# Two attention loops with one step less of lookahead, and the value product ahead of the transposes

### What does this kernel compute?

```python
def one_block(args):                      # MLA: 8 heads, query blocks of 128
    qb, blk = args
    q_idx, k_idx = block_indices(blk, s)
    allowed = chunk_allowed(q_idx, k_idx)
    logits = jnp.einsum('bhqd,bhkd->bhqk', qb, k_t).astype(jnp.float32) * scale
    logits = jnp.where(allowed[None, None], logits, NEG_INF)
    probs = jax.nn.softmax(logits, axis=-1).astype(v_t.dtype)
    return jnp.einsum('bhqk,bhkd->bhqd', probs, v_t)

def block(args):                          # DSA: 8 heads
...
    iscore = jnp.where(causal[None], iscore, -jnp.inf)
    _, sel = lax.top_k(iscore, topk)
    kv = gather(c_kv, sel)
    s = jnp.einsum('bqhc,bqkc->bqhk', ql, kv).astype(jnp.float32) * ATT_SCALE
    valid = sel <= qpos[None, :, None]
    s = jnp.where(valid[:, :, None, :], s, -jnp.inf)
    p = jax.nn.softmax(s, axis=-1).astype(kv.dtype)
    return jnp.einsum('bqhk,bqkc->bqhc', p, kv)
```

### What was edited?

It acts on the loops of both attentions, which share their code. TensorE issues the scores of unit n + 2 ahead of the transposes of unit n, where it issued those of n + 3. VectorE does `score` of n + 1 ahead of `share` of n, where it did that of n + 2. ScalarE does `exp` of n ahead of `turned` of n - 1, where it did that of n + 1. The buffers s are used modulo 3 instead of 4, and pT of the DSA attention has one head's room instead of two. The value product of head h stands ahead of the transposes of unit 4h + 4 instead of behind them.

```diff
--- before.py
+++ after.py
@@ -321,7 +321,7 @@
 
         S3 = areas([("qT", (8, SEQ)), ("q_idx", (4, SEQ)), ("k_idx", (SEQ,)), ("small", (NT, 344)),
                     ("kvT", (2, SEQ)), ("kT", (8, SEQ)), ("v", (NT, D)), ("sel", (3, SEQ)),
-                    ("score", (SEQ,)), ("s", (4, SEQ)), ("pT", (2, NT, SEQ))])
+                    ("score", (SEQ,)), ("s", (3, SEQ)), ("pT", (1, NT, SEQ))])
 
         S4 = areas([("yT", (8, SEQ)), ("q", (8, SEQ)), ("k", (8, SEQ)), ("v", (8, SEQ)), ("z", (2, NT, HG * DH))])
         BUFFERS = ("tmp", "decay", "A", "AT", "X", "XT", "L0", "L1",
@@ -962,7 +962,7 @@
                 def turns(n):
                     h, q = units[n]
                     to_wait(p_ready)
-                    src = sbuf[:, n % 4, :]
+                    src = sbuf[:, n % 3, :]
                     turn("act", [src[:, k * P:(k + 1) * P] for k in range(q + 1)])
                     mark[name, "T", n] = done["act"]
 
@@ -980,10 +980,9 @@
                 N = len(units)
                 scores(0)
                 scores(1)
-                scores(2)
                 for n in range(N + 1):
-                    if n + 3 < N:
-                        scores(n + 3)
+                    if n + 2 < N:
+                        scores(n + 2)
                     if name == "mla" and n % 4 == 0 and n < N:
                         modulation_sums(2 + n // 4)
                     if name == "mla" and n % 4 == 1:
@@ -993,10 +992,10 @@
                         mark["rows turned", j, q] = done["act"]
                     if name == "mla" and n % 4 == 2:
                         modulation(2 + n // 4)
+                    if n >= 1 and units[n - 1][1] == NT - 1:
+                        values(units[n - 1][0])
                     if n < N:
                         turns(n)
-                    if n >= 1 and units[n - 1][1] == NT - 1:
-                        values(units[n - 1][0])
                 if name != "mla":
                     taken("dve")
 
@@ -1747,11 +1746,11 @@
                 def score(n):
                     h, q = units[n]
                     w = (q + 1) * P
-                    if n >= 4:
-                        dve.wait_ge(act_full, mark[name, "T", n - 4])
+                    if n >= 3:
+                        dve.wait_ge(act_full, mark[name, "T", n - 3])
                     b = take()
 
-                    V(dve.tensor_tensor_reduce(s[:, n % 4, 0:w], b[:, 0:w], bias_of(q), -scale, -BIG, ALU.add, ALU.min,
+                    V(dve.tensor_tensor_reduce(s[:, n % 3, 0:w], b[:, 0:w], bias_of(q), -scale, -BIG, ALU.add, ALU.min,
                                                neg_max[:, n % 4:n % 4 + 1]), dve_free)
 
                 def share(n):
@@ -1759,14 +1758,13 @@
                     wait_next(e_ready)
                     r = row_sum[:, n % 4:n % 4 + 1]
                     V(dve.reciprocal(r, r))
-                    V(ts(s[:, n % 4, 0:w], s[:, n % 4, 0:w], r, None, ALU.mult), p_ready)
+                    V(ts(s[:, n % 3, 0:w], s[:, n % 3, 0:w], r, None, ALU.mult), p_ready)
 
                 N = len(units)
                 score(0)
-                score(1)
                 for n in range(N + 1):
-                    if n + 2 < N:
-                        score(n + 2)
+                    if n + 1 < N:
+                        score(n + 1)
                     if name == "mla" and n % 4 == 3:
                         modulation(2 + n // 4)
                     if name == "mla" and n == 24:
@@ -2571,7 +2569,7 @@
                 def exp(n):
                     w = (units[n][1] + 1) * P
                     act.wait_ge(dve_free, mark[name, "S", n])
-                    v = s[:, n % 4, 0:w]
+                    v = s[:, n % 3, 0:w]
                     C(act.activation(v, v, ACT.Exp, bias=neg_max[:, n % 4:n % 4 + 1], scale=-1.0,
                                      accum_out=row_sum[:, n % 4:n % 4 + 1]), e_ready)
 
@@ -2582,10 +2580,9 @@
                     copy_out(pT[:, h % nbuf, 0:q + 1, q * P:(q + 1) * P],
                              take()[:, 0:(q + 1) * P].rearrange("p (a b) -> p a b", a=q + 1))
                 N = len(units)
-                exp(0)
                 for n in range(N + 1):
-                    if n + 1 < N:
-                        exp(n + 1)
+                    if n < N:
+                        exp(n)
                     if n >= 1:
                         turned(n - 1)
                     if name == "mla" and n % 4 == 0 and n < N:
```

### What does the profiler show before the change?

One profiled execution on the slowest core, in us unless ns is written; L12 is line 12 of the kernel. 1 busy time (PEld: TensorE's weight loads), 2 busy tenths in 40 slices (PEclk: granted clock), 3 DMA queues, 4 the chain that ended last, 5 costly groups with the idle time before them and its releaser, 6 DMA issues.

```text
span 2298.7 us, 24664 instructions
## 1 busy us (share of the span) xinstructions
PE 2113.0 (92%) x9190; PEld 1353.3 (59%) x9190; DVE 1203.4 (52%) x2145; ACT 439.0 (19%) x901; POOL 124.8 (5%) x159
## 2 busy tenths in 40 slices
PE   6998898999999999998899999999996999999882
PEld 3445445888888745434688488888854333433331
DVE  3685654666676533388687357776446221121114
ACT  1115541101100010204211445410110000000003
POOL 0000000000000000000000044300000000010000
PEclk9999988999999999999999999999996999999997
DMA  7117600523122212121022100042443999999994
GB/s 269 46 59 277 233 1 7 150 74 110 37 102 101 95 59 89 58 74 37 22 89 74 37 2 1 1 147 74 147 185 127 391 428 425 427 426 426 426 425 192
DMA packets 97293, 364.71 MB, mean 159 GB/s; under 512 B 10396, under 2 KB 19281, under 8 KB 84625
## 3 DMA queue, kind: packets, MB, share of 16 engines
q1 hardware_dynamic: 86337, 340.62, 38.3%
q0 software_dynamic: 8720, 20.89, 2.4%
q10 hardware_dynamic: 2112, 1.57, 0.2%
HBM read 357.00 MB, written 17.57 MB: 163 GB/s over the span
## 4 chain that ended last, share of the span: by engine, by line
PE 75%; DVE 13%; DMA 7%; issue 3%; ACT 1%; SPq 0%; DVEq 0%; POOL 0%; ACTq 0%; POOLq 0%
PE bank L738 51%; PE bank L1528 8%; PE bank L1523 5%; PE bank L804 3%; PE bank L1218 2%; DMA mem<-in_w_gate 2%; DMA mem<-in_w_down 2%; DMA mem<-in_w_up 2%; PE bank L974 2%; DVE mem L2105 1%; DVE mem L2104 1%; PE bank L849 1%; PE bank L1504 1%; DMA mem<-in_w_in 1%; PE bank L1158 1%
## 5 line engine op out<-in xcount | busy, mean ns | idle before, releaser
L738 PE MATMUL bank<-mem 128*128 128x256 f32 (+7 forms) x5024 | 1360.7, 432 | 31.1 <-ACT mem L2517 12.8
L738 PEld LDWEIGHTS bank<-mem 128*128 128x128 f32 (+2 forms) x5024 | 937.0, 193 | 407.1 <-issue 264.9
L1528 PE MATMUL bank<-mem 128*64 128x512 f32 x1248 | 282.9, 608 | 31.9 <-DMA mem<-in_w_gate 11.3
L1528 PEld LDWEIGHTS bank<-mem 128*64 128x64 f32 x1248 | 94.4, 139 | 210.7 <-issue 197.7
L2517 ACT ACTIVATE mem<-bank 128x512 f32<-128x512 f32 (+5 forms) x269 | 136.6, 508 | 352.3 <-PE bank L738 153.0
L2453 DVE TENSOR_TENSOR mem<-mem,bank 128x512 f32<-128x512 f32 x19 | 13.1, 690 | 276.3 <-PE bank L1528 203.9
L804 PE MATMUL bank<-mem 128*128 128x128 f32 (+1 forms) x708 | 118.8, 301 | 39.4 <-DVE mem L1762 13.4
L804 PEld LDWEIGHTS bank<-mem 128*128 128x128 f32 (+1 forms) x708 | 88.5, 152 | 94.4 <-DVE mem L1762 38.3
L1523 PE MATMUL bank<-mem 128*128 128x512 f32 x288 | 129.8, 606 | 6.8 <-ACT mem L2800 4.1
L2631 ACT ACTIVATE mem<-bank 128x512 f32<-128x512 f32 (+1 forms) x62 | 36.3, 585 | 462.7 <-PE bank L738 461.1
L1523 PEld LDWEIGHTS bank<-mem 128*128 128x128 f32 x288 | 54.4, 192 | 77.1 <-issue 68.7
(11 more groups left out here) (347 smaller groups left out, 1694.2 us busy)
## 6 DMA issues: line engine op xcount, KB each, us to landing
mem<-in_w_gate SPq DMA_DIRECT2D x37, 2048.0 KB, 25.4
mem<-in_w_up SPq DMA_DIRECT2D x37, 2048.0 KB, 24.6
mem<-in_w_down SPq DMA_DIRECT2D x36, 2048.0 KB, 25.8
mem<-in_w_in SPq DMA_DIRECT2D x18, 2048.0 KB, 7.5
mem<-in_w_ada SPq DMA_DIRECT2D x12, 2048.0 KB, 7.9
mem<-in_w_out SPq DMA_DIRECT2D x4, 2048.0 KB, 13.1
mem<-in_w_ple_gate SPq DMA_DIRECT2D x2, 2048.0 KB, 7.8
mem<-in_w_br_att SPq DMA_DIRECT2D x2, 2048.0 KB, 7.7
```

The source lines that it names most:

```text
L738: last = pe.matmul(o, l, r, start=(i == 0), stop=(i == len(pairs) - 1))
L1528: last_ = pe.matmul(o[here, :], lhs[:, k, here], w[:, k, cols], start=(k == 0), stop=(k == kk - 1))
```

### What were the times without the change?

| | |
|---|---|
| time, median of 3 runs | 2302.59 us (2300.5 to 2306.45) |
| the profiled execution | 2300.5 us, span 2298.7 us |
| PE (TensorE matmul) busy | 2113.0 us, 92% |
| DVE (VectorE) busy | 1203.4 us, 52% |
| ACT (ScalarE) busy | 439.0 us, 19% |
| MLA attention loop | about 182 to 258 us of the span |
| DSA attention loop | about 1059 to 1113 us of the span |

### Did it help?

Change in run time: +0.72%.

The changed kernel takes 2320.91 us (median, 2319.14 to 2322.25) against 2303.94 us of the kernel before in the same comparison: +17.0 us, a ratio of 1.0072 (95% interval 1.0058 to 1.0085). It is slower.

A forecast was written before the change was run, and what follows sets the result against it. TensorE was taken to set the pace in MLA (busy 73.3 of 76 us), with waits for VectorE in DSA (43.9 of 54); 2302.6 + 6 (MLA) + 0 (DSA) was put at 2308 us, range 2299 to 2320.

The forecast's parts named there:

- What bounds the stretch: Both loops: TensorE busy 73.3 of 76 us in MLA, under 3 us to win; DSA 43.9 of 54, about 1 us wait a head.
- The chain in MLA: MLA head, third unit: turned-rows copy, exp, share in sequence, 2.2 us with handovers, against about 1.4 us of TensorE work.
- Its size: MLA loop: new TensorE wait of about 0.8 us a head, counted as 0.7 x 8 = +6 us.
- The clock: TensorE's clock level in the loops: the prediction had no term for a change of it.
- the second step that failed: DSA loop: earlier value product against a 0.3 us longer score and more TensorE work, cancelling: 0 us, between -4 and +2.
- The rival: Three quarters of DSA's 1 us wait a head gone, MLA loses nothing: 2296.5 us; chance of faster by over 0.3%: 0.09.
- The tail: Stretch behind the last DSA head to the kernel's end: the prediction had no term for it.

### Why was the prediction wrong: right chain, two terms too small?

The change made the kernel slower by 17.0 us (2303.94 to 2320.91 us). The main cause is ScalarE's new order in the MLA attention: the exp of a unit (a head has four, one to four blocks of 128 keys wide) is done right before the copy of the unit before it, one unit later than it had been, and so behind other copies that wait for TensorE. The division by the row sum on VectorE (`share`) and the transposes on TensorE come later with it. With this order alone the kernel took 2319.34 us against 2306.61 (+12.7); with everything else changed and this order put back, 2310.02 us against 2306.61 (+3.4). Of the 14.1 us by which the MLA loop grew, from the first to the last copy of a value product (`put`), 12.6 went when the order was put back, and 8.5 when only the exps of two units a head were moved ahead of the woven copies (2314.91 us against 2306.98).

Point by point:

- **What bounds the stretch: right.** The forecast read MLA as paced by TensorE, with under 3 us to win, and DSA as having about 1 us of wait a head. The early value product is the one part that gives more slack. With it alone, the MLA loop won 1.4 us and the DSA loop nothing, and the total did not move (2306.05 against 2306.61 us).
- **The chain in MLA: right.** Forecast was a chain of turned-rows copy, exp, `share`, three-block transposes, with a new TensorE wait of 0.8 us a head. Measured in a head at the full clock: copy 0.60, exp 0.62 and 0.19, `share` 0.17 and 0.42, in all 2.12 us to the transposes, and a wait of 0.99 us ahead of them, 1.21 us in the last head.
- **Its size: the first step that failed.** The forecast put it at 0.7 us a head, +6 us in all; the MLA loop grew by 14.1 us. Of these, 8.3 us are waits of TensorE, 4.7 us the lower clock (below), and 1.1 us is matmul work that the later scores moved into the last head. The waits were undersized in two ways. The forecast gave TensorE 1.4 us of work beside the chain, and there were 1.13 us from the start of the copy to the end of the modulation product. And it left out a second wait, ahead of the four-block transposes, whose exp stands behind the same chain: 0.35 us in the heads at full clock, and 0.80 instead of 0.60 us in the two heads that had one before. That second wait stayed (0.69 us) when only the woven copies were put behind.
- **The clock: put at nothing.** In three places of the changed MLA loop TensorE ran at the lower of its two levels (1.2 instead of 2.4 GHz) for a while, in two heads behind the two waits for `share` (0.99 and 0.35 or 0.37 us) and in the last head behind waits of 1.21, 0.79 and 0.84 us. The granted clock of the first six heads was 1.00 before and 0.95 after. Heads with a dip took 12.21 and 12.23 us, against 10.56 and 10.57 us of heads with the same matmuls at full clock, and the last value product 3.97 us against 2.34: about 1.6 us each, and by TensorE's busy time 4.7 of the 14.1 us. With ScalarE's order put back the granted clock was 1.00 in the whole loop again. The Trainium skill, page "TensorE: Matmul & The Clock Gate", section "HAM oscillation — how this bites in real kernels", has waits of TensorE for transfers bring the lower clock back. In the MLA loop the trace agrees as to the direction (more waits, more dips), though most heads with the same waits kept the full clock. The DSA loop does not agree: its last value product went from the lower clock to the full one (3.94 to 2.39 us), though the waits ahead of it had grown from 2.3 to 2.7 us. What decides between a dip and none is open.
- **DSA: the second step that failed.** The forecast took gains and losses there as cancelling. The loop grew by 3.6 us (7.50 instead of 6.93 us a head, in which TensorE was idle for 1.42 instead of 0.97 us), and it would have been some 5 us if its last value product had not come out of the lower clock (3.94 us before, 2.39 after). The forecast had the new wait for the four-block score (0.35 us) but took the early value product as a gain that pays for it. There was none to have: with only the value product moved, the DSA loop took 49.31 us, as before (49.28). Nor is the term one part's: in this loop the shorter score lookahead alone cost 8.1 us, ScalarE's order alone nothing, and ScalarE's order together with the early value product 3.2 us.
- **The rival: wrong in both halves.** It had the early value product take away three quarters of the 1 us wait in each DSA head, with nothing lost in MLA (2296.5 us). The wait ahead of the three-block transposes in DSA went from 0.97 to 1.15 us, and MLA lost 14.1 us.
- **The tail: not in the forecast.** Behind the last DSA head the changed kernel took 5.8 us more in the profiled execution, which is told below.

That ScalarE does not go round a copy that waits is what the traces show throughout: in one head it stood idle for 1.00 us, up to 231.42 us, ahead of the copy of the turned rows, while the exp behind that copy had had its scores since 226.35 us. The Trainium skill says the same on the page "PSUM — Partial Sum Buffer", section "Engine vs sequencer instructions": ScalarE's queue is a strict first-in-first-out queue.

In short: the direction and the chain were found from the rows, and the forecast failed as it followed one wait of a head where there were two, gave TensorE too much work beside it, put the lower clock at nothing, and called the other loop even.

### What carries over to other kernels?

A helper engine with little work (ScalarE, 19% busy) still needs its place in the order: work that feeds the bottleneck and is ready belongs ahead of a copy that waits for the bottleneck. Where lookahead is cut, follow every wait of a whole period, not the first one, since the delayed chain reaches the next units too, and look up the granted clock head by head: here a third of the MLA loop's loss was a lower clock. Parts of such a reordering must be tested inside the whole change as well as alone: here two parts alone cost 12.7 and 13.9 us, and the whole 17.0.

### What did the hardware show that was not expected?

The stretch from the last DSA `put` to the end, whose program is the same in all kernels, took 1184.6 to 1186.5 us in the four traces with the shorter score lookahead (and the smaller buffers that go with it), and 1179.2 to 1181.4 us in the four without. Over half of it is seen at the start of the experts. There TensorE waits for a DMA, transposes, and does 16 matmuls. Before and after:

```profile
1799.21 1.16 PE L1504 MATMUL bank<-mem 128*128 128x128 f32 x8 [1.91 <-DMA mem<-x_rows,ints]
...
1801.54 7.13 PE L1523 MATMUL bank<-mem 128*128 128x512 f32 x16 [0.69 <-ACT mem L2800]
```

```profile
1814.68 1.16 PE L1503 MATMUL bank<-mem 128*128 128x128 f32 x8 [2.57 <-DMA mem<-x_rows,ints]
...
1817.30 9.79 PE L1522 MATMUL bank<-mem 128*128 128x512 f32 x16 [0.69 <-ACT mem L2797]
```

The granted clock of that stretch is 1.00 before and 0.81 after:

```profile
1794.00:1809.00 15.00, 12.40 (x38) 5.72 (x38) 4.35 (x7) 0.60 (x1) 1.10 (x1) 1.00 0.94 397
```

```profile
1809.00:1827.00 18.00, 14.74 (x36) 6.54 (x34) 4.07 (x6) 0.60 (x1) 1.10 (x1) 0.81 0.80 338
```

So 0.7 us is a longer wait and about 2.7 us a clock that fell here and did not fall before, some 680 us behind the changed loops. All eight traces divide in the same way: with the short lookahead the wait is 2.29 to 2.67 us and the 16 matmuls take 9.74 to 9.98 us, without it the wait is 1.91 to 2.10 us and they take 7.13 or 7.14 us. Why an earlier, shorter lookahead should make that wait longer stays open, and so does whether the longer wait is what brought the clock down: no run changed the start of the experts by itself. It also stays open why, with the short lookahead, DSA is faster with ScalarE's new order (7.50 us a head) than with the old one (8.03 us).
